# Entry of a delta-rule recurrence in another order: earlier loads of masks and first blocks, second substitution in two parts, transposes between the levels

## The chip, the cores and the metric

The kernel runs on one core of one Trainium2 chip. The metric is the device time of one execution in microseconds (us); the median of three runs of the kernel before is 1517.1 us (1514.38 to 1517.43).

## What is computed

One step of a hybrid layer on 640 tokens (128 of a prompt, 512 of a sample): a SwiGLU, a mixer, a second SwiGLU, with norms and modulation between. The mixer holds the part that the change touches, a gated delta rule run over the tokens in both directions. Cut to what matters:

```python
proj = h @ w_in                                     # 28 column strips of 128, and 16 gate columns
u = _conv3(cc * ch, conv_w); y_conv = cb * u        # strips 16 to 27
q, k, v = split(silu(_conv3(qkv, dn_conv_w)))       # strips 0 to 11; q, k unit norm
# per chunk of tokens, for each of two directions and four heads:
lmat = where(strict, (k * beta) @ k.T * decay, 0)
tmat = triangular_solve(eye + lmat, eye)            # the inverse of a unit triangular matrix
u = tmat @ (v * beta); w = tmat @ (k * beta * exp(gc))
v_new = u - w @ s                                   # step of the recurrence
o = qg @ s + qk @ v_new
s = s * g_last + kg.T @ v_new
```

The kernel cuts the 640 tokens into five chunks of 128. The inverse of each 128 x 128 triangle comes from its 16 x 16 diagonal blocks, which are solved by substitution, and three levels of products that join blocks of 16, 32 and 64.

## The kernel before

Every engine has its own program, written by hand with semaphores. TensorE (PE) multiplies with weights and activations split in a high and a low half. ScalarE (ACT, `split_hi`) and VectorE (DVE, `split_lo`) make the halves of the weights; SyncE (SP) issues nearly all loads. GpSimd (POOL) makes the operands of the recurrence.

While PE does the last strips of the mixer's input product (`n` = 16 to 27), the five chunks are prepared in two directions: ten groups, each with the masked products LT and QK (`products` on PE, `prepare` on DVE), which SP stores to memory (`prep_store`). SP also packs the 16 x 16 diagonal blocks of two chunks at a time (`pack`), DVE solves them (`sub_start`, `sub_rows`, `sub_end`: 15 rows, from 1 x 1 to 15 x 15), and SP stores the solved blocks (`unpack`). The second such batch (chunks 2 and 3) is solved at `n` = 25, ahead of the tenth `prepare`; the third (chunk 4) in pieces between the levels of the second chunk.

Then comes the entry. PE transposes k and v of all five chunks, ten times four transposes into ps0 and ps1 by turns (L739); ACT moves k to `ktok`, DVE moves v to `vtok`. SP loads level masks (`lev`), block mask (`blk`), solved blocks (`rt16`) and LT of the first chunk (`dn_load_t`), then QK (`dn_load_o`), then the start state `Sc`. POOL expands solved blocks into `Tm` and `Rm` (`expand`, L1834) and masks LT into NTa, NTb (`mask`, L1843). A level m on PE is `level_x` (L755) and `level_tr` (L766, L767), each for d = 0 and 1; ACT copies the first one's result to `Xm`, DVE adds the second one's to `Tm` (L1699) and `Rm` (L1703). Behind the three levels stand `v_product` (L787), and with the level-0 product of the next chunk between, `s_product` (L794) and `o_product`. From the second chunk on a `w_product` and two `VD` subtractions stand in level 1. All queues run in the order in which they are written: what stands behind a waiting instruction waits too. In particular SP's program says:

```python
dn_load_t(0)
dn_load_o(0)
sp.wait_ge(tok_tr, 10)        # all ten transposes done: Sc overwrites v's place
... Sc loads ...
for n in range(1, NC):
    dn_load_t(n)              # rt16, LT and ke of chunk n, d = 0 then d = 1
```

## Time and profile before

| | |
|---|---|
| median of three runs | 1517.1 us |
| the profiled execution's own time | 1514.96 us |
| its span in the trace | 1513.1 us |
| PE busy | 1445.8 us (96%) |
| DVE, ACT, POOL busy | 690.1, 401.7, 112.9 us |
| granted TensorE clock, mean | 0.979 of full |

Times in the rows are microseconds from the span's start, durations in microseconds. Between the time of an execution and its span lie 1.9 us outside the trace. A row of a timeline that has xN holds N merged instructions, and its bracket says how long the engine sat idle ahead of it and what ended that; a row without a bracket followed on its engine at once. A product of four heads counts x8, a transpose of four heads x4. The granted clock is 1.00 at 2.4 GHz and 0.50 at 1.2 GHz.

### The profile page before, as it was taken

To read this page: it belongs to the slowest core of one execution; us is meant where nothing else is said; L and a number is where in the kernel's file an instruction comes from. 1 tells how busy PE (TensorE), PEld (TensorE's weight loads), DVE (VectorE), ACT (ScalarE), POOL (GpSimd) and SP (SyncE) were. 2 spreads that over 40 slices of the span, in tenths; PEclk is the share of its full clock that TensorE was granted. 3 is DMA by queue.
4 is the path that set the end of the run, shared out by engine and by line. 5 is a ranking of instruction groups with operands and counts; after the bars stand their busy time and mean duration, and the time that the engine had idled before them with its cause. 6 is when DMAs were issued, how large, how long until landed. Compare 5 with 4: busy or idle time off the path is not lost.

```text
span 1513.1 us, 24131 instructions
## 1 busy us (share of the span) xinstructions
PE 1445.8 (96%) x9932; PEld 1398.4 (92%) x9932; DVE 690.1 (46%) x1203; ACT 401.7 (27%) x596; POOL 112.9 (7%) x92
## 2 busy tenths in 40 slices
PE   5899999999999999999987999899999999999996
PEld 2787899999999999999986999899999999999996
DVE  2433344444323326566476665554444354442222
ACT  3321112122122226553222212232221221222222
POOL 0000000000000000002342664000000000000000
PEclk9899999999999999999998999999999999999998
DMA  9687522222222222222544333021222222222222
GB/s 342 247 297 274 166 67 80 68 73 74 72 77 77 74 72 70 70 57 84 158 135 124 104 91 88 15 84 57 83 69 69 83 69 69 83 63 77 77 67 80
DMA packets 221459, 154.73 MB, mean 102 GB/s; under 512 B 22437, under 2 KB 208206, under 8 KB 217294
## 3 DMA queue, kind: packets, MB, share of 16 engines
q1 hardware_dynamic: 219936, 153.06, 32.7%
q8 instruction: 52, 0.85, 0.2%
q10 hardware_dynamic: 1454, 0.68, 0.2%
q14 instruction: 17, 0.14, 0.0%
HBM read 140.47 MB, written 13.24 MB: 102 GB/s over the span
## 4 chain that ended last, share of the span: by engine, by line
PE 90%; DVE 4%; DMA 1%; ACT 1%; POOL 1%; issue 1%; SPq 1%; ACTq 0%; DVEq 0%; POOLq 0%
PE ps L521 72%; PE ps L883 3%; PE ps L563 2%; PE ps L755 2%; PE ps L767 1%; PE ps L766 1%; PE ps L594 1%; DMA w_raw<-in_w_ffn_in 1%; DVE sub_tmp L1534 1%; PE ps L869 1%; PE ps L802 1%; DVE sub_x L1537 1%; POOL Tm L1834 1%; DVE ss L1610 1%; PE ps L804 1%
## 5 line engine op out<-in xcount | busy, mean ns | idle before, releaser
L521 PE MATMUL ps<-h_hi,w_hi 128*128 128x320 f32 (+1 forms) x1824 | 427.1, 315 | 3.1 <-DVE w_lo L1266 3.1
L521 PE MATMUL ps<-h_lo,w_hi 128*128 128x320 f32 (+1 forms) x1824 | 421.7, 312 | 0.0
L521 PE MATMUL ps<-h_hi,w_lo 128*128 128x320 f32 (+1 forms) x1824 | 420.4, 312 | 0.0
L942 ACT ACTIVATE w_hi<-w_raw 128x1024 fp32r<-128x1024 f32 (+1 forms) x172 | 178.7, 1040 | 808.4 <-PE ps L521 742.9
L521 PEld LDWEIGHTS ps<-h_hi,w_hi 128*128 128x128 f32 x1824 | 310.0, 190 | 17.0 <-issue 12.9
L521 PEld LDWEIGHTS ps<-h_hi,w_lo 128*128 128x128 f32 x1824 | 309.9, 190 | 0.0
L521 PEld LDWEIGHTS ps<-h_lo,w_hi 128*128 128x128 f32 x1824 | 309.2, 190 | 0.0
L1266 DVE TENSOR_TENSOR w_lo<-w_raw,w_hi 128x1024 fp32r<-128x1024 f32 (+1 forms) x172 | 207.9, 1209 | 185.3 <-ACT w_hi L942 181.5
L1336 DVE TENSOR_TENSOR pn<-ps,rinv 128x320 f32<-128x320 f32 (+1 forms) x144 | 64.1, 487 | 274.3 <-PE ps L521 263.5
L521 PE MATMUL ps<-g_hi,w_hi 128*128 128x320 f32 x704 | 160.7, 310 | 0.0
L521 PE MATMUL ps<-g_hi,w_lo 128*128 128x320 f32 x704 | 160.5, 309 | 0.0
L521 PE MATMUL ps<-g_lo,w_hi 128*128 128x320 f32 x704 | 160.5, 309 | 0.0
L521 PEld LDWEIGHTS ps<-g_hi,w_lo 128*128 128x128 f32 x704 | 117.8, 188 | 0.0
L521 PEld LDWEIGHTS ps<-g_hi,w_hi 128*128 128x128 f32 x704 | 117.6, 188 | 0.0
L521 PEld LDWEIGHTS ps<-g_lo,w_hi 128*128 128x128 f32 x704 | 117.5, 188 | 0.0
L1336 DVE TENSOR_TENSOR sa<-ps,rinv 128x320 f32<-128x320 f32 x88 | 39.2, 487 | 133.5 <-PE ps L521 115.1
L1406 DVE SCALAR_TENSOR_TENSOR x<-ps,gate,x 128x128 f32<-128x128 f32 (+2 forms) x72 | 27.2, 434 | 89.8 <-PE ps L521 66.9
L1816 POOL TENSOR_TENSOR DT<-tri,s_g 128x512 f32<-128x512 f32 x10 | 11.3, 1138 | 754.6 <-ACT s_kgs L1093 686.7
L1354 DVE SCALAR_TENSOR_TENSOR pn<-pn,sa 128x128 f32<-128x128 f32 x88 | 44.7, 549 | 4.3 <-ACT sa L1018 1.1
L1171 ACT ACTIVATE Xm<-ps 128x512 f32<-128x512 f32 x30 | 17.9, 597 | 99.3 <-PE ps L755 99.3
L1018 ACT ACTIVATE sa<-sa 128x128 f32<-128x128 f32 x88 | 44.1, 548 | 0.0
L767 PE MATMUL ps<-Rm,Xm 128*128 128x128 f32 x240 | 41.5, 279 | 0.0
(233 smaller groups left out, 1289.2 us busy)
## 6 DMA issues: line engine op xcount, KB each, us to landing
w_raw<-in_w_ffn_in SPq DMA_DIRECT2D x88, 512.0 KB, 3.7
ada_w<-in_w_ada SPq DMA_DIRECT2D x32, 1024.0 KB, 6.5
w_raw<-in_w_ffn_out SPq DMA_DIRECT2D x32, 448.0 KB, 3.5
w_raw<-in_w_mix_in SPq DMA_DIRECT2D x28, 512.0 KB, 3.7
w_raw<-in_w_ffn_out SPq DMA_DIRECT2D x16, 512.0 KB, 3.8
ada_w<-in_w_ada SPq DMA_DIRECT2D x8, 512.0 KB, 4.0
w_raw<-in_w_mix_out SPq DMA_DIRECT2D x8, 512.0 KB, 5.1
d_lt<-LTp SPq DMA_DIRECT2D x10, 256.0 KB, 2.2
```

The costliest lines, as they stand in the source:

```text
L521: last = pe.matmul(to[a_slot][b], w, m[:, k0 + k, part[b]], start=start and k == 0 and n == 0, stop=stop and k == kt - 1 and n == 2)
L563: last = pe.matmul(adap[32 * g:32 * g + 32, 0:width], ccol[:, k, :], ada_w[:, s, g * width:(g + 1) * width], start=k == 0, stop=k == KD - 1)
L755: last = pe.matmul(hs(bank[d][3], h), nt[:, h, :], Tm[d][:, h, :], start=True, stop=True)
L767: last = pe.matmul(hs(bank[d][2], h), Xm[d][:, h, :], R[:, h, :], start=True, stop=True)
L883: last = pe.matmul(acc[s][b], w, m[:, k % 4, PART[b]], start=k == 0 and n == 0, stop=k == KD - 1 and n == 2)
L942: nc.scalar.activation(w_hi[:, slot, 0:kt * P], w_raw[:, slot, 0:kt * P], ACT.Copy).then_inc(hi_ready, 1)
L1018: last = nc.scalar.activation(sa[:, t0:t1], sa[:, t0:t1], ACT.Silu, bias=sa[:, T + g:T + g + 1])
L1171: nc.scalar.activation(flat(Xm[d]), bank[d][3][:, :], ACT.Copy).then_inc(xm_rdy[d], 1)
L1266: nc.vector.tensor_tensor(w_lo[:, slot, 0:kt * P], w_raw[:, slot, 0:kt * P], w_hi[:, slot, 0:kt * P].bitcast(F32), ALU.subtract).then_inc( ...
L1336: last = nc.vector.tensor_tensor(dst[:, PARTW[b]], accw[a_slot][b], rinv[:, PARTW[b]], ALU.mult)
L1354: last = nc.vector.scalar_tensor_tensor(out=dst[:, t0:t1], in0=pn[:, t0:t1], scalar=pn[:, T + g:T + g + 1], in1=other[:, t0:t1], op0=ALU.a ...
L1406: last = nc.vector.scalar_tensor_tensor(out=x[:, j, t0:t0 + b1 - b0], in0=acc[a_slot][bnk][:, b0:b1], scalar=gate[:, m, j, i:i + 1], in1=x ...
```

## The change

- Masks `lev` and `blk` are loaded at strip 18 into the place of `ss`; `rt16` moves there too, so that the first chunk's solved blocks can be loaded (`load_rt`) ahead of the end of the strips.
- On SP `unpack(1)` and `pack(2)` go behind the first chunk's loads.
- On DVE the tenth `prepare` goes ahead of the second substitution, which is cut: rows 1 to 10 ahead of strip 26's work, rows 11 to 15 behind it.
- Transposes are taken chunk by chunk into ps1 (k) and ps5 (v). Those of chunks 0 and 1 stand ahead of the levels, those of chunks 2, 3 and 4 in level 0, 1 and 2 of the first chunk, between `level_x` and `level_tr`.
- The splits of the first two units of the output weights go from ahead of the first chunk's levels into levels 0 and 1 of the second chunk.

```diff
-        lev = sb("lev", [P, 2 * LEVELS, P], F32, at=at_g + 40 * B)
+        lev = sb("lev", [P, 2 * LEVELS, P], F32, at=at_g + 36 * B)
...
@@ SP, inside the loop over strips
+                if n == 18:
+                    sp.wait_ge(qn_rdy, 4)
+                    sp.dma_start(lev[:, :, :], consts[:, C_LEV:C_LEV + 2 * LEVELS * P].rearrange("p (a b) -> p a b", b=P)
+                                 ).then_inc(in_lev, 16)
+                    sp.dma_start(blk[:, :], consts[:, C_BLK:C_BLK + P]).then_inc(in_lev, 16)
@@ SP, behind the loads of w_mo
-            unpack(1)
-            pack(2)
-            sp.wait_ge(y_rdy, 4)
...
+            def load_rt(n, d):
+
+                sp.wait_ge(st_rt[d], 32 * (n + 1))
+                for kind in range(2):
+                    sp.dma_start(rt16[d][:, n % 2, kind, :].rearrange("p (h c) -> p h c", h=HEADS),
+                                 view(d_rt[n, d, kind], [[BS, P], [P * BS, HEADS], [1, BS]])
+                                 ).then_inc(in_rt[n % 2][d], 16)
+
+            for d in range(2):
+                load_rt(0, d)
             sp.wait_ge(mm_done, U_MO)
...
             dn_load_t(0)
             dn_load_o(0)
+            unpack(1)
+            pack(2)
             sp.wait_ge(tok_tr, 10)
@@ PE
+            def tokens(t):
...
+                for isv in range(2):
+                    if t > 0:
+                        pe.wait_ge((tok_evA, tok_evB)[isv], t)
+                    for h in range(HEADS):
+                        last = pe.transpose(ps[1 + 4 * isv][:, h * P:h * P + P],
+                                            qkv[:, (8 if isv else 4) + h, t * P:t * P + P], ident[:, :])
+                    last.then_inc(tok_tr, 1)
+
+            tokens(0)
+            tokens(1)
...
+                        if n < 0:
+                            tokens(2 + m)
                         for d in range(2):
                             level_tr(n + 1, d, m)
@@ ACT, in the levels
+                        if n < 0:
+                            tok(2 + m)
+                        if n == 0 and m < 2:
+                            split_hi(U_MO + m, m, KD, U_MO // 2)
@@ DVE, inside the loop over strips
                 if 0 <= n - PREP0 - 2 < GROUPS_DN:
                     prepare(*divmod(n - PREP0 - 2, 2))
+                if n == PREP0 + 11:
+                    sub_start(1)
+                    sub_rows(BS - 2, 5)
...
-                if n == PREP0 + 10:
-                    sub_start(1)
-                    sub_rows(BS - 2, 0)
+                if n == PREP0 + 11:
+                    sub_rows(4, 0)
                     sub_end()
@@ DVE, in the levels
+                        if n < 0:
+                            tok(2 + m)
...
                         i = 3 * n + m
+                        if 0 <= i < 2:
+                            split_lo(U_MO + i, i, KD)
@@ POOL
             pool.wait_ge(mm_done, U_MO)
+            pool.wait_ge(tok_tr, 1)
...
+                for d in range(2):
+                    mask(n, d, 2)
                 if n == 0:
                     pool.wait_ge(tok_evA, NC)
-                for d in range(2):
-                    mask(n, d, 2)
+                    pool.wait_ge(y_rdy, 4)
```

How this moves instructions is shown on SP first, from the first chunk's loads to those of the second. Before (rt_0 and LT_140 are of direction 0, rt_1 and LT_141 of direction 1):

```order
L460 DMA rt_0_96<-d_rt 128x4x16 [waits st_rt0,mm_done]
L460 DMA rt_0_96<-d_rt 128x4x16
L468 DMA LT_140<-d_lt 128x4x128 [waits st_lt0]
L460 DMA rt_1_97<-d_rt 128x4x16 [waits st_rt1]
L460 DMA rt_1_97<-d_rt 128x4x16
L468 DMA LT_141<-d_lt 128x4x128 [waits st_lt1]
L480 DMA QK_134<-d_qk 128x512 [waits st_qk0]
L480 DMA QK_135<-d_qk 128x512 [waits st_qk1]
L488 DMA Sc_158<-in_state_dn_fwd 128x4x128 [waits tok_tr]
L488 DMA Sc_159<-in_state_dn_bwd 128x4x128
L460 DMA rt_0_96<-d_rt 128x4x16 [waits st_rt0]
L460 DMA rt_0_96<-d_rt 128x4x16
```

And of the change (L454 is the load of solved blocks, L487 that of QK, L412 a store of solved blocks, L403 a pack, L497 the load of the start state, which waits for the tenth transpose):

```order
L487 DMA QK_134<-d_qk 128x512 [waits st_qk0]
L487 DMA QK_135<-d_qk 128x512 [waits st_qk1]
L412 DMA d_rt<-sub_x 32x256 [waits solved]
L412 DMA d_rt<-sub_xt 32x256 x2
L412 DMA d_rt<-sub_x 32x256 x2
L412 DMA d_rt<-sub_xt 32x256 x2
L412 DMA d_rt<-sub_x 32x256
L403 DMA sub_u<-d_lt 32x16x16 [waits st_lt0,solved]
L403 DMA sub_u<-d_lt 32x16x16 [waits st_lt1]
L497 DMA Sc_158<-in_state_dn_fwd 128x4x128 [waits tok_tr]
L497 DMA Sc_159<-in_state_dn_bwd 128x4x128
L454 DMA rt_0_96<-d_rt 128x4x16 [waits st_rt0]
```

The first chunk's loads now stand ahead of the stores of the second substitution and the pack of the third, and the loads of the second chunk, as before, behind Sc.

On DVE, in the second chunk's level 1 and behind it, there stood before:

```order
L1699 TENSOR_TENSOR Tm_133<-Tm_133,ps 128x512 [waits tr_mm1]
L1703 TENSOR_TENSOR Rm_1_147<-Rm_1_147,ps 128x512 [waits rr_rdy1]
L1710 TENSOR_TENSOR VD_152<-vtok,ps 128x512 [waits w_mm0]
L1710 TENSOR_TENSOR VD_153<-vtok,ps 128x512 [waits w_mm1]
L1534 TENSOR_TENSOR sub_tmp<-sub_n,sub_x 128x4x4
L1537 TENSOR_REDUCE sub_x<-sub_tmp 128x4 [waits dve_step]
L1534 TENSOR_TENSOR sub_tmp<-sub_n,sub_x 128x5x5 [waits dve_step]
L1537 TENSOR_REDUCE sub_x<-sub_tmp 128x5 [waits dve_step]
L1534 TENSOR_TENSOR sub_tmp<-sub_n,sub_x 128x6x6 [waits dve_step]
L1537 TENSOR_REDUCE sub_x<-sub_tmp 128x6 [waits dve_step]
L1703 TENSOR_TENSOR Rm_0_146<-Rm_0_146,ps 128x512 [waits rr_rdy0,tr_mm0,dve_step]
L1703 TENSOR_TENSOR Rm_1_147<-Rm_1_147,ps 128x512 [waits rr_rdy1,tr_mm1]
```

And now, with the same operations under new line numbers (L1734 is `VD`, L1286 the low half of the weights, L1554 and L1557 the substitution's rows):

```order
L1727 TENSOR_TENSOR Rm_1_147<-Rm_1_147,ps 128x512 [waits rr_rdy1]
L1734 TENSOR_TENSOR VD_152<-vtok,ps 128x512 [waits w_mm0]
L1734 TENSOR_TENSOR VD_153<-vtok,ps 128x512 [waits w_mm1]
L1286 TENSOR_TENSOR w_lo<-w_raw,w_hi 128x1024 [waits hi_ready]
L1554 TENSOR_TENSOR sub_tmp<-sub_n,sub_x 128x4x4
L1557 TENSOR_REDUCE sub_x<-sub_tmp 128x4 [waits dve_step]
L1554 TENSOR_TENSOR sub_tmp<-sub_n,sub_x 128x5x5 [waits dve_step]
L1557 TENSOR_REDUCE sub_x<-sub_tmp 128x5 [waits dve_step]
L1554 TENSOR_TENSOR sub_tmp<-sub_n,sub_x 128x6x6 [waits dve_step]
L1557 TENSOR_REDUCE sub_x<-sub_tmp 128x6 [waits dve_step]
L1727 TENSOR_TENSOR Rm_0_146<-Rm_0_146,ps 128x512 [waits rr_rdy0,tr_mm0,dve_step]
L1727 TENSOR_TENSOR Rm_1_147<-Rm_1_147,ps 128x512 [waits rr_rdy1,tr_mm1]
```

One `w_lo` now stands between `VD` and the fourth row of the third substitution, ahead of the two additions to Rm (L1727). The other one stands in the same way ahead of that substitution's start.

On PE, at the first chunk's levels, the change has (L750 is a transpose, L769 `level_x`, L780 `level_tr`):

```order
L750 MATMUL ps1<-ident_66,qkv_77 128x128 [waits tok_evA]
L750 MATMUL ps1<-ident_66,qkv_77 128x128 x3
L750 MATMUL ps5<-ident_66,qkv_77 128x128 [waits tok_evB]
L750 MATMUL ps5<-ident_66,qkv_77 128x128 x3
L769 MATMUL ps3<-Tm0_132,NTa0_128 128x128 [waits qk_rdy1,lt_rdy1,nt_rdy0,qk_rdy0,t_rdy0,lt_rdy0,acc_free1]
L769 MATMUL ps3<-Tm0_132,NTa0_128 128x128 x3
L769 MATMUL ps7<-Tm1_133,NTa1_129 128x128 [waits t_rdy1,nt_rdy1]
L769 MATMUL ps7<-Tm1_133,NTa1_129 128x128 x3
L750 MATMUL ps1<-ident_66,qkv_77 128x128 [waits tok_evA]
L750 MATMUL ps1<-ident_66,qkv_77 128x128 x3
L750 MATMUL ps5<-ident_66,qkv_77 128x128 [waits tok_evB]
L750 MATMUL ps5<-ident_66,qkv_77 128x128 x3
```

Before, no transpose stood there, and all of them ahead of the first of these products. Now ps5, the place of v, is free for chunk 1 only when DVE has moved chunk 0's v (tok_evB).

## Rows read from the trace of the kernel before


**Rows 1.** The page: the span, and part 1, busy time of each engine.

```profile
span 1513.1 us, 24131 instructions
...
PE 1445.8 (96%) x9932; PEld 1398.4 (92%) x9932; DVE 690.1 (46%) x1203; ACT 401.7 (27%) x596; POOL 112.9 (7%) x92
```

**Rows 2.** Timeline of PE, 804 to 850: start, us, engine, line, operation, [idle before, releaser].

```profile
809.27 1.03 PE L739 MATMUL ps<-ident,qkv 128*128 128x128 f32 x8
...
826.38 2.05 PE L755 MATMUL ps<-Tm,NTa 128*128 128x128 f32 x8 [5.58 <-POOL NTa L1843]
...
835.05 2.12 PE L755 MATMUL ps<-Tm,NTb 128*128 128x128 f32 x16
...
840.58 2.12 PE L755 MATMUL ps<-Tm,NTa 128*128 128x128 f32 x16
...
844.38 2.10 PE L787 MATMUL ps<-vtok,Rm 128*128 128x128 f32 x16
846.32 1.95 PE L755 MATMUL ps<-Tm,NTb 128*128 128x128 f32 x16
```

**Rows 3.** Timeline of DVE, 740 to 890: the last two strips and the entry.

```profile
795.46 0.41 DVE L1523 TENSOR_TENSOR sub_n<-sub_u,sub_mask 64x256 f32<-64x256 f32 x1
...
801.71 0.38 DVE L1534 TENSOR_TENSOR sub_tmp<-sub_n,sub_x 128x121 f32<-128x121 f32 x1
...
806.34 1.12 DVE L1506 SCALAR_TENSOR_TENSOR LTp<-ps,s_beta,DT 128x128 f32<-128x128 f32 x4
...
807.97 0.89 DVE L1336 TENSOR_TENSOR pn<-ps,rinv 128x320 f32<-128x320 f32 x2
...
812.50 0.89 DVE L1336 TENSOR_TENSOR pn<-ps,rinv 128x320 f32<-128x320 f32 x2
...
814.36 0.69 DVE L1631 COPY vtok<-ps 128x512 f32<-128x512 f32 x1
```

**Rows 4.** Timeline of ACT in the same stretch, at the last strips.

```profile
795.10 1.12 ACT L1107 ACTIVATE DT<-ps,s_ngc 128x128 f32<-128x128 f32 x4
```

**Rows 5.** Timeline of POOL in the same stretch: entry and second chunk.

```profile
821.68 2.24 POOL L1834 TENSOR_TENSOR Tm<-rt,blk 128x512 f32<-128x512 f32 x1 [28.05 <-DMA rt<-d_rt]
...
845.46 1.28 POOL L1843 TENSOR_TENSOR NTb<-LT,lev 128x512 f32<-128x512 f32 x1
```

**Rows 6.** Timeline of SP's queue in the same stretch: issues for the second chunk.

```profile
822.15 0.43 SPq L488 DMA_DIRECT2D Sc<-in_state_dn_fwd  x1
...
836.98 0.98 SPq L460 DMA_DIRECT2D rt<-d_rt  x2
...
838.55 0.50 SPq L472 DMA_DIRECT2D ke<-d_ke  x1
```

**Rows 7.** DMA issues by line, 740 to 890: KB each, median us to landing.

```profile
ke<-d_ke SPq DMA_DIRECT2D x6, 256.0 KB, 3.5
...
rt<-d_rt SPq DMA_DIRECT2D x16, 32.0 KB, 3.0
```

**Rows 8.** Windows: busy us of each engine, granted TensorE clock, DMA share, GB/s.

```profile
827.00:830.00 3.00, 2.81 (x13) 2.52 (x13) 0.00 (x0) 0.60 (x1) 3.00 (x4) 0.50 0.16 26
833.00:836.00 3.00, 3.00 (x28) 2.92 (x27) 2.04 (x4) 0.00 (x0) 3.00 (x4) 1.00 0.08 20
```

**Rows 9.** Timeline of DVE: the same step at 708.85 and at 773.77.

```profile
708.85 1.01 DVE L1354 SCALAR_TENSOR_TENSOR uu<-pn,cc 128x128 f32<-128x128 f32 x2
...
773.77 3.03 DVE L1354 SCALAR_TENSOR_TENSOR uu<-pn,cc 128x128 f32<-128x128 f32 x2
```

**Rows 10.** Timeline of DVE, inside the second chunk's levels.

```profile
859.27 0.69 DVE L1699 TENSOR_TENSOR Tm<-Tm,ps 128x512 f32<-128x512 f32 x1
...
863.81 1.29 DVE L1534 TENSOR_TENSOR sub_tmp<-sub_n,sub_x 128x25 f32<-128x25 f32 x1
```

**Rows 11.** Timeline of PE: value products and level product of the third chunk.

```profile
866.58 2.05 PE L787 MATMUL ps<-VD,Rm 128*128 128x128 f32 x16 [0.21 <-DVE Rm L1703]
...
870.89 1.16 PE L755 MATMUL ps<-Tm,NTa 128*128 128x128 f32 x8 [1.37 <-POOL NTa L1843]
```

More of the change, by code:

```diff
@@ L184, in hybrid_layer @@
         identb = sb("identb", [P, P], BF16, at=at_g + 43 * B + 1536)
-        lev = sb("lev", [P, 2 * LEVELS, P], F32, at=at_g + 40 * B)
-        blk = sb("blk", [P, P], F32, at=at_g + 40 * B + 3072)
-        rt16 = [sb(f"rt16_{d}", [P, 2, 2, HEADS * BS], F32, at=at_g + 40 * B + 3584 + 1024 * d) for d in range(2)]
+        lev = sb("lev", [P, 2 * LEVELS, P], F32, at=at_g + 36 * B)
+        blk = sb("blk", [P, P], F32, at=at_g + 36 * B + 3072)
+        rt16 = [sb(f"rt16_{d}", [P, 2, 2, HEADS * BS], F32, at=at_g + 36 * B + 3584 + 1024 * d) for d in range(2)]
         gsm = {}
@@ L209, in hybrid_layer @@
                for i, name in enumerate(("u", "n", "x", "xt", "tmp", "mask"))}
-        spots = [at_h + 2048 * i for i in range(20)] + [at_g + 36 * B + 2048 * i for i in range(5)] + \
+        spots = [at_h + 2048 * i for i in range(20)] + [at_g + 40 * B + 2048 * i for i in range(5)] + \
                 [at_g + 32 * B + 6144 + 2048 * i for i in range(2)] + [at_g + 8 * B + 2048 * i for i in range(5)]
@@ L457, in dn_load_t @@
                         sp.wait_ge(rr_rdy[d], 4 * (n - 2) + 1)
-                    sp.wait_ge(st_rt[d], 32 * (n + 1))
-                    for kind in range(2):
-                        sp.dma_start(rt16[d][:, n % 2, kind, :].rearrange("p (h c) -> p h c", h=HEADS),
-                                     view(d_rt[n, d, kind], [[BS, P], [P * BS, HEADS], [1, BS]])
-                                     ).then_inc(in_rt[n % 2][d], 16)
+                    if n > 0:
+                        load_rt(n, d)
                     if n > 0:
@@ L728, in _ @@
                     row(*divmod(g + 1, 2))
-            for n in range(10):
-                t, isv = divmod(n, 2)
-                if n == 0:
+            def tokens(t):
+                if t == 0:
                     pe.wait_ge(qs_rdy, 12)
-                if n < 2:
                     acc_wait(A_MO // 2, 0)
-                else:
-                    pe.wait_ge((tok_evA, tok_evB)[n % 2], n // 2)
-                for h in range(HEADS):
-                    last = pe.transpose(ps[n % 2][:, h * P:h * P + P],
-                                        qkv[:, (8 if isv else 4) + h, t * P:t * P + P], ident[:, :])
-                last.then_inc(tok_tr, 1)
+                    for d in range(2):
+                        pe.wait_ge(dt_rdy[d], NC)
+                for isv in range(2):
[7 more added lines that the diff above has]
+            tokens(1)
             acc_wait(A_MO // 2, 1)
-            pe.wait_ge(tok_evA, 5)
-            pe.wait_ge(tok_evB, 5)
+            for d in range(2):
+                pe.wait_ge(lt_rdy[d], NC)
+                pe.wait_ge(qk_rdy[d], NC)
             bank = [[ps[4 * d + i] for i in range(4)] for d in range(2)]
@@ L834, in _ @@
             for n in range(-1, NC):
+                if n == 0:
+                    pe.wait_ge(tok_evA, NC)
+                    pe.wait_ge(tok_evB, NC)
                 if n >= 0:
@@ L1154, in tok @@
                         act.wait_ge(st_qk[d], 16 * (3 * NC - 2))
-                nc.scalar.activation(ktok[:, t, :], ps[0][:, :], ACT.Copy).then_inc(tok_evA, 1)
-            for t in range(NC):
-                tok(t)
-            for j in range(2):
-                split_hi(U_MO + j, j, KD, U_MO // 2)
+                nc.scalar.activation(ktok[:, t, :], ps[1][:, :], ACT.Copy).then_inc(tok_evA, 1)
+            tok(0)
+            tok(1)
             bank = [[ps[4 * d + i] for i in range(4)] for d in range(2)]
@@ L1618, in _, with tok @@
                     sub_end()
-                if n == PREP0 + 10:
-                    sub_start(1)
-                    sub_rows(BS - 2, 0)
+                if n == PREP0 + 11:
+                    sub_rows(4, 0)
                     sub_end()
-            for t in range(NC):
+            def tok(t):
                 dve.wait_ge(tok_tr, 2 * t + 2)
@@ L1630, in _ @@
                         dve.wait_ge(st_qk[d], 16 * (3 * NC - 2))
-                nc.vector.tensor_copy(vtok[:, t, :], ps[1][:, :]).then_inc(tok_evB, 1)
-            for j in range(2):
-                split_lo(U_MO + j, j, KD)
+                nc.vector.tensor_copy(vtok[:, t, :], ps[5][:, :]).then_inc(tok_evB, 1)
+            tok(0)
+            tok(1)
             bank = [[ps[4 * d + i] for i in range(4)] for d in range(2)]
@@ L1859, in _ @@
                     mask(n, d, 1)
+                for d in range(2):
+                    mask(n, d, 2)
                 if n == 0:
                     pool.wait_ge(tok_evA, NC)
-                for d in range(2):
-                    mask(n, d, 2)
+                    pool.wait_ge(y_rdy, 4)
                 for d in range(2):
```

5 lines of the change are left out of this document (1 added, 4 removed).

## Prediction, made blind

> **What bounds the kernel now.** I read the page first: PE is busy for 96% of a span of 1513.1 us [rows 1], so the whole can move only where PE waits. The change touches one such place, the entry of the recurrence, so next I read PE's timeline from 804 on. The reader is to see three things in it [rows 2]. The transposes begin at 809.27; two groups of four cost 1.03 us together when nothing holds them. The first level product starts only at 826.38, after 5.58 us idle, and the releaser is POOL's mask. From there to 846.32 no row has a bracket: level 1 begins at 835.05, level 2 at 840.58, the value products at 844.38, each as soon as PE is free. So 17.1 us of entry are mostly waiting, and what follows is PE's own work. POOL's rows say why it is late: its first expansion runs at 821.68, after 28.05 us of waiting for the load of solved blocks [rows 5]. DVE's rows show what stands ahead of that: the second substitution from 795.46, the tenth group's products at 806.34, two strips at 807.97 and 812.50, the first v at 814.36 [rows 3].
>
> **The entry, step by step.** On DVE the tenth group now goes first. Its exponentials end at 796.2 [rows 4]; its products take 807.97 - 806.34 = 1.6 us [rows 3], so they end at 798.0 instead of 808.0. SP's stores follow early and nothing waits for them any more. Rows 1 to 10 of the substitution take 801.71 - 795.46 = 6.25, to 804.3. Strip 26 takes 812.50 - 807.97 = 4.5, to 808.8. Rows 11 to 15 take 806.34 - 801.71 = 4.6, to 813.4. The last strip takes 814.36 - 812.50 = 1.9. So chunk 0's v would be moved at 815.3, 0.9 later than now. POOL starts when four transposes are done, about 809.8, 12 us earlier than now, as masks and solved blocks are long there.
>
> Here the two engines meet. The same DVE step of two instructions took 1.01 us at 708.85 and 3.03 us at 773.77, beside POOL's products [rows 9]; a DVE product of 25 elements took 1.29 us when POOL's expansion ran [rows 10]. Both read two tensors in SBUF, and each meeting costs up to one POOL instruction, some 1.0 us. Behind 809.8 DVE has five or six such instructions (rows 13 to 15, the copy, the last strip's two sums). None met costs 0, all met 6 us; I take four meetings, 4 us, as the lone case of two sums had two meetings. So chunk 0's v is moved at 819.3. That matters through a new wait: PE may write chunk 1's v into ps5 only then, and this stands ahead of the first level product. With the copy and four transposes the product starts at 820.7, 5.7 us ahead of 826.38.
>
> The stretch to level 1 was 835.05 - 826.38 = 8.7 us [rows 2], at half clock at first: the granted clock was 0.50 from 827 to 830 and 1.00 from 833 [rows 8]. PE will again have idled, from 811.3 to 819.4, so I keep the half clock. Eight transposes are added; they let the clock rise while they run, so I charge 0.4 and not 0.9: level 1 at 829.8, 5.3 early. Levels 1 and 2 had no idle, so their transposes cost their full 0.9 each: level 2 at 836.2, value products at 840.9, 3.5 early. That would be the gain.
>
> A sentence on how rows and a page are read together: POOL's first expansion before took 2.24 us, not 1.27 [rows 5], and both heavy DMA traffic and DVE's weight splits ran beside it. If DMA traffic were the cause, no meetings would need to be counted. The Trainium skill, SBUF — State Buffer, section "SBUF: two separate sides", says that DMA ports and engine ports can't contend, but that VectorE, with two SBUF inputs, and GpSimd lock a shared port pair for a whole instruction; by that rule splits next to expansions cost both, by the other reading the sum below would be about 5 us smaller. By that rule, the trace agrees: 1.29 us for 25 elements.
>
> **Where the gain goes.** SP holds the start state and, behind it, all loads of the second chunk until the tenth transpose. Now this ends at 820.8, and they are issued from 822.15 on [rows 6], 19 us ahead of need. After the change the tenth transpose stands in level 2: 836.2 + 2.0 for its level product + 0.9 = 839.1. Behind it: Sc twice, 1.0 us; then for each direction two loads of solved blocks and LT, 838.55 - 836.98 = 1.6, and ke 0.5 [rows 6]. The second load for direction 0 is issued at 840.6 and lands 3.0 later [rows 7], at 843.6; ke of direction 0, issued at 841.7, lands 3.5 later at 845.2; ke of direction 1, issued at 843.8, lands at 847.3. POOL needs 1.25 per instruction: expansion 843.7 to 845.0, mask to 846.4, expansion to 847.7, mask to 848.9. Today that mask is done at 845.46 + 1.28 = 846.7 [rows 5], and PE comes for it at 846.32 + 0.9 = 847.2 [rows 2]. So here the kernel is 1.7 us late instead of 3.5 early. Besides, PE has idled from 842.8 to 846.4, and the product it then does may run at half clock (bounds: 0 and, if the four state and output products too, 3); I take 0.8. Place of this: +2.5.
>
> **The moved splits.** Ahead of the first chunk they cost PE nothing, as it waited for POOL. In the second chunk's level 0 a split (1.15 us, half of a merged pair) pushes the addition to Tm that now starts at 859.27 without idle [rows 10]; 1.8 us of `w_product` stand between that and the product that needs it, so this one is hidden. The second stands between `VD` and substitution rows 4 to 6. The value products at 866.58 waited 0.21 us for the Rm additions behind those rows [rows 11]: no cover. It costs 1.15, plus meetings: today one of the three rows met POOL [rows 10]; shifted later, the split and all three can, 0 to 3 more, and rows 7 to 9 likewise. Against it stands slack: the third chunk's product waited 1.37 us for POOL anyway [rows 11]. Bounds 0 and 6; I take 1.15 + 2 + 1.2 - 1.4 = 3.0, nearer the row with one meeting in three. Later chunks repeat what they did, so nothing is given back.
>
> **Sum.** +2.5 + 3.0 = +5.5 us. The profiled execution's own 1514.96 (span 1513.1 and 1.9 around it) becomes 1520.5. It lay 2.1 us under the median of 1517.1, so I predict 1522.6. What a measurement can tell from no change is 0.2%, 3.0 us.
>
> **Rivals.** *Gain kept (faster), 0.08.* The second chunk's operands come in time. It decides at the tenth transpose: at 837.4 or sooner POOL's mask is done by 847.2, and at about 834 the 3.5 us of gain are whole. For it: POOL could start 12 us earlier. Against it: my sum has 839.1, and needs none of the four meetings to reach 835. If so and the splits are hidden, 1517.1 - 3.5 = 1513.6.
>
> *Splits hidden, 0.15.* Only the late loads remain: +2.5, 1519.6. For it: 1.37 us slack at the third chunk. Against: the value products had 0.21 us idle on DVE already.
>
> *No lock, 0.08.* DVE and POOL don't hold each other: v at 815.3, tenth transpose at 835.8, mask 1.6 early, clock +0.8, split +1.15: 1517.4. Against: rows 9 and 10.
>
> *Compound, 0.15.* Every DVE product of the second chunk's levels 1 and 2 meets POOL, the value products wait for over 4 us, and PE does them at half clock: +9, 1526.1.
>
> *Forecast, 0.54.*
>
> The change does what it says; there is no rival in which the order is not as written, as all queues are in order.
>
> **How the numbers follow.** Slower by over 0.2%, above 1520.1: the forecast (0.53 of its 0.54) and the compound, 0.68. Within: 0.15 + 0.08 + 0.01 = 0.24. Faster: 0.08. The range leaves out the gain kept below and the far end of the compound above: 1516.5 to 1526.5. The likeliest case's own range is 1520 to 1525.
>
> **What would show it.** First level product near 820.7, level 1 near 829.8, value products near 841. The tenth transpose near 839, and POOL's first expansion of the second chunk released by the load of solved blocks, not by PE. A bracket of 2 to 4 us on PE ahead of the second chunk's level-0 products. DVE's small products at about 1.2 us beside POOL's in 810 to 819 and 866 to 878, and value products of the second chunk waiting for Rm by some 3 us. I am wrong if the load of solved blocks lands ahead of 841, or if DVE reaches the Rm additions without such long rows.

## The result, and the profile after

Before: 1517.43 us (median of 7, 1514.38 to 1519.84). Changed: 1522.78 us (median of 7, 1521.25 to 1525.44). Ratio 1.0039, 95% interval 1.0027 to 1.005: 5.9 us slower by the ratio, 5.35 by the medians, and "no change" lies outside the interval. A second series of the changed kernel, below, gave 1.003 (1.0017 to 1.0042). The profiled execution of the changed kernel took 1522.59 us. Its page, the rows that answer to [rows 1]:

```profile
span 1520.2 us, 24134 instructions
...
PE 1447.9 (95%) x9932; PEld 1401.1 (92%) x9932; DVE 694.7 (46%) x1203; ACT 401.2 (26%) x596; POOL 112.8 (7%) x92
```

The work is the same to 2 us on PE; the span is 7.1 us longer. The timeline of PE (start, us, engine, line, operation, idle before and its releaser) answers to [rows 2]; L750 is the transposes, L769 `level_x`, L801 `v_product`, L808 `s_product`:

```profile
811.29 1.03 PE L750 MATMUL ps<-ident,qkv 128*128 128x128 f32 x8
812.58 0.66 PE L750 MATMUL ps<-ident,qkv 128*128 128x128 f32 x4 [0.25 <-ACT ktok L1174]
821.06 1.11 PE L750 MATMUL ps<-ident,qkv 128*128 128x128 f32 x4 [7.83 <-DVE vtok L1653]
821.97 3.53 PE L769 MATMUL ps<-Tm,NTa 128*128 128x128 f32 x16
...
829.78 2.12 PE L769 MATMUL ps<-Tm,NTb 128*128 128x128 f32 x16
...
836.19 2.12 PE L769 MATMUL ps<-Tm,NTa 128*128 128x128 f32 x16
838.15 1.04 PE L750 MATMUL ps<-ident,qkv 128*128 128x128 f32 x8
...
840.95 2.02 PE L801 MATMUL ps<-vtok,Rm 128*128 128x128 f32 x16
847.57 2.08 PE L769 MATMUL ps<-Tm,NTb 128*128 128x128 f32 x8 [4.59 <-POOL NTb L1870]
850.00 2.08 PE L769 MATMUL ps<-Tm,NTb 128*128 128x128 f32 x8 [0.36 <-POOL NTb L1870]
851.87 1.40 PE L808 MATMUL ps<-VN,kg 128*128 128x128 f32 x8
```

The first transposes stand at 811.29, not at 809.27. In the profiled executions of the kernels below this row stood anywhere from 809.22 to 811.26, at 810.08 in a second one of the changed kernel, and one and the same kernel (7 below) had it at 811.26 in one execution and at 809.88 in another. So I take most of the 2.02 us for how this execution ran. Whether some of it belongs to the change is not settled: the two traces with the old order have 809.27 and 809.87, the twelve with the new one 810.42 on average. I count from the first transpose of each trace. Then the first level product comes 6.4 us earlier than before (10.7 us behind it instead of 17.1) and the value products 5.4 us earlier (29.7 for 35.1). That is a gain, and it is gone eleven us later: the bracket of 4.59 us stands where [rows 2] has none, and the state products come 1.7 us later (40.6 for 38.8). SP's queue and POOL in that stretch, the answers to [rows 6] and [rows 5]:

```profile
839.22 0.40 SPq L497 DMA_DIRECT2D Sc<-in_state_dn_fwd  x1
...
840.21 1.05 SPq L454 DMA_DIRECT2D rt<-d_rt  x2
...
842.07 0.50 SPq L479 DMA_DIRECT2D ke<-d_ke  x1
```

```profile
844.52 1.25 POOL L1861 TENSOR_TENSOR Tm<-rt,blk 128x512 f32<-128x512 f32 x1 [2.98 <-DMA rt<-d_rt]
846.25 1.26 POOL L1870 TENSOR_TENSOR NTb<-LT,lev 128x512 f32<-128x512 f32 x1 [0.47 <-DMA ke<-d_ke]
...
848.68 1.26 POOL L1870 TENSOR_TENSOR NTb<-LT,lev 128x512 f32<-128x512 f32 x1
```

SP starts on the second chunk's loads 1 us behind the tenth transpose's end (838.15 + 1.04 = 839.19), POOL idles for the solved blocks and then for ke, issued at 842.07 and used at 846.25. The last mask is done at 849.94, and PE starts on it at 850.00.

Inside the second chunk, DVE's rows answer to [rows 10], and PE's to [rows 11]:

```profile
868.03 2.21 DVE L1286 TENSOR_TENSOR w_lo<-w_raw,w_hi 128x1024 fp32r<-128x1024 f32 x1
870.16 1.25 DVE L1554 TENSOR_TENSOR sub_tmp<-sub_n,sub_x 128x16 f32<-128x16 f32 x1
...
871.65 0.99 DVE L1554 TENSOR_TENSOR sub_tmp<-sub_n,sub_x 128x25 f32<-128x25 f32 x1
...
873.37 1.29 DVE L1727 TENSOR_TENSOR Rm<-Rm,ps 128x512 f32<-128x512 f32 x2
```

```profile
874.11 3.78 PE L801 MATMUL ps<-VD,Rm 128*128 128x128 f32 x16 [3.63 <-DVE Rm L1727]
877.68 3.01 PE L769 MATMUL ps<-Tm,NTa 128*128 128x128 f32 x16
880.53 1.06 PE L808 MATMUL ps<-VN,kg 128*128 128x128 f32 x8
```

The split, and two meetings with POOL behind it (small products that took about 1 us longer than alone), hold the additions to Rm for which the value products wait 3.63 us, 0.21 before. They then take 3.78 us instead of 2.05. The windows (busy us of each engine, granted clock, DMA share, GB/s) say that both waits are followed by the clock's lower level, as in [rows 8]:

```profile
845.00:850.00 5.00, 2.08 (x8) 1.78 (x9) 0.00 (x0) 0.32 (x1) 4.53 (x5) 0.58 0.41 117
...
874.00:880.00 6.00, 5.89 (x28) 5.89 (x29) 5.77 (x10) 0.37 (x1) 5.84 (x6) 0.51 0.00 0
```

From the first transpose, the value products of the second chunk are 5.5 us late and its state products 6.6; later chunks keep this. At the end of the recurrence PE's small products of squares take 2.84 us where they took 4.03 before, so some is given back.

### The profile page after: what moved, and what is told of

The parts are those of the page before. It is cut to its first block, busy times and chain, and to the rows that moved or that the text cites. A ratio compares the mean times of both kernels' runs of the same rounds, so it can differ in the third digit from the quotient of the medians.

```text
span 1520.2 us, 24134 instructions
## 1 busy us (share of the span) xinstructions
PE 1447.9 (95%) x9932; PEld 1401.1 (92%) x9932; DVE 694.7 (46%) x1203; ACT 401.2 (26%) x596; POOL 112.8 (7%) x92
## 4 chain that ended last, share of the span: by engine, by line
PE 89%; DVE 4%; issue 2%; POOL 2%; DMA 1%; ACT 1%; ACTq 0%; SPq 0%; DVEq 0%; POOLq 0%
PE ps L530 72%; PE ps L902 3%; PE ps L572 2%; PE ps L769 1%; PE ps L603 1%; PE ps L781 1%; DMA w_raw<-in_w_ffn_in 1%; PE ps L780 1%; DVE ss L1633 1%; PE ps L888 1%; DVE sub_tmp L1554 1%; PE ps L816 1%; DVE w_lo L1286 1%; PE ps L683 1%; PE ps L684 1%
## 5 line engine op out<-in xcount | busy, mean ns | idle before, releaser
L1286 DVE TENSOR_TENSOR w_lo<-w_raw,w_hi 128x1024 fp32r<-128x1024 f32 (+1 forms) x172 | 207.5, 1207 | 186.7 <-ACT w_hi L961 183.1
L1356 DVE TENSOR_TENSOR sa<-ps,rinv 128x320 f32<-128x320 f32 x88 | 39.2, 487 | 134.5 <-PE ps L530 115.1
```

The source lines that it names most:

```text
L1286: nc.vector.tensor_tensor(w_lo[:, slot, 0:kt * P], w_raw[:, slot, 0:kt * P], w_hi[:, slot, 0:kt * P].bitcast(F32), ALU.subtract).then_inc( ...
L1356: last = nc.vector.tensor_tensor(dst[:, PARTW[b]], accw[a_slot][b], rinv[:, PARTW[b]], ALU.mult)
```

## The experiments

Every kernel was timed in turns with the kernel before, in three series (the second on another chip), in which the kernel before had medians of 1517.2 (kernels 1 to 4), 1516.5 (5 to 8, without the repeat) and 1517.4 us (the changed kernel again, 7 again, 9 and 10). The table has the median, the ratio to the kernel before with its 95% interval, and from the profiled execution of each how many us behind its own first transposes four things began: the first level product, the value products of the first chunk, its state products, the value products of the second chunk; and the squares at the end of the recurrence. Differences of ratios between kernels carry some 2 us of uncertainty. Each column is one execution: the two of the changed kernel lie 0.6 us apart at most, the two of kernel 7 lie 0.7 apart, but 1.9 at the squares.

| kernel | median | ratio (interval) | level | value | state | value 2 | squares |
|---|---|---|---|---|---|---|---|
| before | 1517.2 | 1 | 17.1 | 35.1 | 38.8 | 57.3 | 137.9 |
| changed | 1522.8 | 1.0039 (1.0027, 1.005) | 10.7 | 29.7 | 40.6 | 62.8 | 144.4 |
| changed, again | 1521.6 | 1.003 (1.0017, 1.0042) | 10.7 | 29.5 | 40.0 | 62.3 | 144.1 |
| 1 splits back | 1517.3 | 1.0003 (0.999, 1.0016) | 10.7 | 29.5 | 40.1 | 60.6 | 141.0 |
| 2 loads ahead | 1516.3 | 0.9994 (0.9984, 1.0005) | 10.7 | 29.4 | 36.0 | 57.8 | 138.5 |
| 3 both | 1512.7 | 0.9975 (0.9966, 0.9983) | 10.7 | 29.3 | 35.8 | 54.3 | 134.2 |
| 4 before, splits moved | 1516.8 | 1.0001 (0.9991, 1.0012) | 15.4 | 32.7 | 36.4 | 58.3 | 138.5 |
| 5 = 3, POOL held back | 1517.3 | 1.0002 (0.9992, 1.0012) | 11.6 | 33.0 | 40.4 | 59.6 | 138.3 |
| 6 = 3, second part late | 1517.0 | 1.0005 (0.9993, 1.0018) | 4.5 | 32.1 | 39.5 | 58.5 | 136.9 |
| 7 = 3, kg behind | 1507.6 | 0.9944 (0.9928, 0.996) | 10.7 | 30.0 | 33.6 | 52.1 | 132.0 |
| 7 again | 1508.1 | 0.9944 (0.9926, 0.9962) | 10.7 | 29.3 | 32.9 | 51.4 | 130.1 |
| 8 = 6 and 7 | 1512.4 | 0.9965 (0.9951, 0.9978) | 4.5 | 32.5 | 36.1 | 54.6 | 135.1 |
| 9 = 7, transposes ahead | 1512.5 | 0.9971 (0.9957, 0.9986) | 15.5 | 31.1 | 34.8 | 53.7 | 134.5 |
| 10 = 8, splits in a gap | 1507.2 | 0.9937 (0.992, 0.9954) | 4.6 | 25.7 | 29.4 | 49.4 | 128.2 |

**1. The moved splits, put back into the changed kernel.**

```diff
+            for j in range(2):                       # DVE, behind tok(0), tok(1)
+                split_lo(U_MO + j, j, KD)            # ACT: split_hi in the same place
-                        if 0 <= i < 2:               # DVE, levels 0 and 1 of the second chunk; ACT likewise
-                            split_lo(U_MO + i, i, KD)
```

> The changed kernel, with both halves of the two splits of the output weight (units 0 and 1) put back right behind the first two token copies, ahead of the first chunk's levels, as the kernel before had them. Forecast's theory: the splits inside levels 0 and 1 of the second chunk cost 3.0 us by the sum and 3.8 us by the two traces (value products of the second chunk 5.5 us late where its second-chunk level 0 was 1.7 late), so this kernel is 3 to 4 us faster than the changed one and 1.4 to 2.4 us slower than the kernel before (ratio 1.001 to 1.0016); the value products of the second chunk come about 2 us behind those of before, not 5.5. Rival (the splits stand in idle time and the lateness comes from the late loads alone): the same time as the changed kernel, ratio 1.0035 or more. A second rival: back in the old place the splits delay the first chunk's levels by their own length and the second chunk's loads with them, and nothing is won.

Measured: 1517.25 us; the value products of the second chunk wait 0.21 us again, as in [rows 11]. PE's timeline:

```profile
871.40 2.05 PE L801 MATMUL ps<-VD,Rm 128*128 128x128 f32 x16 [0.21 <-DVE Rm L1729]
```

By the trace 3.5 us are won at the squares, by the times 4 to 5.5; the profiled execution, 1521.80, was one of the slowest of this kernel's twelve (1513.29 to 1522.14). The second chunk's value products come 3.3 us behind those of before, where some 2 were expected, and its state products 3.7 us ahead of the changed kernel's. The whole comes out even with before, where 1.4 to 2.4 us slower were expected. The first level product and the value products of the first chunk don't move: in their old place the splits are hidden. The rival of hidden splits at the new place falls, and so does the second rival.

**2. The second chunk's loads ahead of the tenth transpose.**

```diff
             pack(2)
+            dn_load_t(1)
             sp.wait_ge(tok_tr, 10)
...
             for n in range(1, NC):
-                dn_load_t(n)
+                if n > 1:
+                    dn_load_t(n)
```

> The changed kernel, with the second chunk's loads (rt, LT and ke of both directions) issued by SP ahead of its wait for the tenth transpose and of the state loads. Forecast's theory: POOL's first expansion of the second chunk starts behind kg at about 841.5 instead of 844.5 and its masked products do not wait for ke any more, so that the second chunk's first level starts 3 to 4 us earlier and the program ends 3 to 4 us earlier than the changed kernel: ratio to before 1.0010 to 1.0020. Rival (another wait of the second chunk, the splits or VectorE's queue, ends as late as the loads did): the end moves by less than 1 us, ratio above 1.003. Second rival: with the loads ahead the transfers of the state land later and the first state products wait for them.

Measured: 1516.27 us. POOL goes from kg straight on, PE waits 1.07 and 1.29 us instead of 4.59 and 0.36, and the second bracket stays:

```profile
840.59 1.26 POOL L1863 TENSOR_TENSOR Tm<-rt,blk 128x512 f32<-128x512 f32 x1
841.82 1.26 POOL L1872 TENSOR_TENSOR NTb<-LT,lev 128x512 f32<-128x512 f32 x1
```

```profile
843.13 1.16 PE L771 MATMUL ps<-Tm,NTb 128*128 128x128 f32 x8 [1.07 <-POOL NTb L1872]
...
868.46 3.67 PE L803 MATMUL ps<-VD,Rm 128*128 128x128 f32 x16 [3.63 <-DVE Rm L1729]
```

The state products come 4.6 us earlier than in the changed kernel (36.0 for 40.6) and the squares 5.9. I had expected 3 to 4, and that is when PE gets its operands: 3.8 us earlier. The rest is the clock: the level product takes 1.16 us for a direction instead of 2.08, where PE has stood still for 1.07 us ahead of it and not for 4.59, and further on the level product behind the value products takes 1.95 us instead of 3.01. By the times this edit alone takes away the loss. The rivals fall.

**3. Both.**

> The changed kernel with both edits: the two splits back ahead of the levels, and the second chunk's loads ahead of the tenth transpose. Forecast's theory, if the two costs add: 6 to 8 us faster than the changed kernel, so 1 to 3 us faster than the kernel before (ratio 0.998 to 0.9995), the 3.5 us that the first chunk gained now being partly kept. Rival (they hide one another, since one wait behind both ends last): no more than 4 us faster than the changed kernel, ratio 1.001 or more. If the whole gain of the first chunk (5.45 us by the traces) is kept, the ratio is 0.9965.

Measured: 1512.73 us, better than the 6 to 8 us that were expected: 10 us faster than the changed kernel and 3.8 faster than before. By the squares the two edits alone win 3.5 and 5.9, together 10.2: they add, as far as one trace of each can tell. Of the first chunk's gain of 5.4 us, 3.0 now reach the state products (35.8 for 38.8), and 3.7 the squares.

**4. The kernel before, with only the splits moved.**

> The kernel before with one part of the change alone: both halves of the two splits of the output weight moved from behind the token copies into levels 0 and 1 of the second chunk, at the same places as in the changed kernel. Forecast's theory: the first chunk's levels start earlier by little (VectorE and ScalarE no longer split ahead of them, at most 2 us, and POOL's first expansions no longer meet the VectorE splits), while the second chunk's reciprocal of the lower work waits for the second split: 1 to 3 us slower than before (ratio 1.0007 to 1.002). Rival (splits are hidden at the new place): the same or up to 2 us faster than before.

Measured: 1516.77 us, no difference where 1 to 3 us slower were expected. The rival has the number and not the cause, as two things cancel. PE's timeline:

```profile
825.29 2.05 PE L755 MATMUL ps<-Tm,NTa 128*128 128x128 f32 x8 [3.65 <-POOL NTa L1841]
...
868.16 3.78 PE L787 MATMUL ps<-VD,Rm 128*128 128x128 f32 x16 [3.62 <-DVE Rm L1699]
```

The second chunk's value products wait 3.62 us, as in the changed kernel. The first chunk's operands come 1.7 us earlier, and its value products 2.4, since POOL's first expansion, at 822.57, takes 1.25 us where it took 2.24 beside the splits [rows 5]. My claim that the splits cost nothing in their old place was thus wrong of the kernel before: they cost 2.4 us by way of POOL. It holds in the changed kernel, where POOL is done with what is urgent when they run.

**5. POOL held back, in the kernel with both edits.**

```diff
-            pool.wait_ge(tok_tr, 1)
+            pool.wait_ge(tok_tr, 4)
```

> The kernel with both edits, with GpSimd's first expansions and masks held back until the fourth group of transposes (two pairs) instead of the first, so that they no longer run beside VectorE's second part of the substitution. What it tells apart: whether the two engines lengthen one another's instructions. Theory: VectorE's product of 169 elements takes 0.46 instead of 1.45 us, the one of 225 elements 0.55 instead of 1.11, the copy of 256 elements 0.38 instead of 0.90 and the two yc shifts 1.01 instead of 2.11, so that the first token copy starts 3 to 3.7 us earlier; GpSimd then starts 5 us later and the first level product 1 to 2.5 us later; the end 1 to 2 us later than with both edits (ratio 0.998 to 0.999). Rival (the long instructions are not due to GpSimd): the rows keep their lengths, and the whole comes 5 us later.

DVE's rows in the changed kernel, beside POOL (the kernel with both edits has the same lengths to 0.02 us), and here, alone:

```profile
812.25 1.45 DVE L1554 TENSOR_TENSOR sub_tmp<-sub_n,sub_x 128x169 f32<-128x169 f32 x1
...
815.01 1.10 DVE L1554 TENSOR_TENSOR sub_tmp<-sub_n,sub_x 128x225 f32<-128x225 f32 x1
...
816.56 0.90 DVE L1560 COPY sub_xt<-sub_x 128x256 f32<-128x256 f32 x1
...
818.29 2.11 DVE L1374 SCALAR_TENSOR_TENSOR yc<-pn,cv 128x128 f32<-128x128 f32 x2
```

```profile
811.45 0.45 DVE L1556 TENSOR_TENSOR sub_tmp<-sub_n,sub_x 128x169 f32<-128x169 f32 x1
...
813.21 0.55 DVE L1556 TENSOR_TENSOR sub_tmp<-sub_n,sub_x 128x225 f32<-128x225 f32 x1
...
814.21 0.38 DVE L1562 COPY sub_xt<-sub_x 128x256 f32<-128x256 f32 x1
...
815.42 1.01 DVE L1376 SCALAR_TENSOR_TENSOR yc<-pn,cv 128x128 f32<-128x128 f32 x2
```

Nothing but POOL's start was moved. Four rows lose 1.00, 0.55, 0.52 and 1.10 us, 3.2 in all, as the theory said: the meetings are real, and PE's wait for the first v falls from 7.8 to 4.6 us. Yet the end is 4.6 us later (4.1 at the squares), more than the 1 to 2 expected. POOL, started at 818.44, now meets the splits: its first mask takes 2.25 and its next expansion 2.24 us, as in [rows 5]:

```profile
818.44 1.26 POOL L1863 TENSOR_TENSOR Tm<-rt,blk 128x512 f32<-128x512 f32 x1 [23.55 <-PE ps L752]
819.65 2.25 POOL L1872 TENSOR_TENSOR NTa<-LT,lev 128x512 f32<-128x512 f32 x1
821.86 2.24 POOL L1863 TENSOR_TENSOR Tm<-rt,blk 128x512 f32<-128x512 f32 x1
```

So keeping the two apart in one place moved the meeting to a worse one.

**6. The second part of the substitution behind the first two v copies.**

```diff
-                if n == PREP0 + 11:
-                    sub_rows(4, 0)
-                    sub_end()
...
             tok(0)
             tok(1)
+            sub_rows(4, 0)
+            sub_end()
```

> The kernel with both edits (splits back, loads ahead), with the second part of the second substitution moved on VectorE from ahead of the first two token copies to behind them, so that TensorE's second pair of transposes does not wait 7.8 us for the copy of the v tokens. VectorE has hardly an idle moment between 809 and 827 in that kernel, and it has to do the rows, the two splits and the copies before it can add the first level's products. Theory: the first level product starts up to 3 us earlier, but VectorE's queue gives it back at its first additions, 0 to 1.5 us are won (ratio to before 0.9965 to 0.9975). Rival: PE's wait was the bound of the entry, 3 us are won (0.9955). Opposite rival: the second chunk's blocks reach memory some 7 us later and the second chunk waits for them: 1 us or more lost (0.998 or above).

Measured: 1516.98 us, a loss of 4.3 by the times and 2.7 at the squares. PE and DVE:

```profile
814.83 1.13 PE L771 MATMUL ps<-Tm,NTa 128*128 128x128 f32 x8 [0.24 <-POOL NTa L1871]
...
828.99 3.75 PE L771 MATMUL ps<-Tm,NTb 128*128 128x128 f32 x16 [5.32 <-issue]
```

```profile
823.19 4.50 DVE L1288 TENSOR_TENSOR w_lo<-w_raw,w_hi 128x1024 fp32r<-128x1024 f32 x2
...
828.21 0.67 DVE L1726 TENSOR_TENSOR Tm<-Tm,ps 128x512 f32<-128x512 f32 x1
```

The 7.8 us wait for v is gone, the first level product starts 6 us sooner, and nothing is won: DVE reaches the first addition only at 828.21, PE stands ahead of level 1 and does it at the lower clock, 3.75 us for 2.12. The profile names no releaser for that wait of 5.32 us; the product starts 0.11 us behind the end of the addition (828.21 + 0.67). The longest bracket on PE wasn't the bound; DVE's queue was, as experiment 10 shows. The theory had named the queue, but not that it would cost more than it gave back, by way of the clock. The opposite rival has the number and not the cause: POOL expands the second chunk's blocks right behind kg, without waiting for them.

**7. kg behind the second chunk's first expansions and masks.**

```diff
                     expand(Tm[d], n, d, 1).then_inc(t_rdy[d], 1)
                     mask(n, d, 0)
+                if n == 1:
+                    pool.wait_ge(tok_evA, NC)
+                    pool.wait_ge(y_rdy, 4)
+                    keys(0)
...
                     mask(n, d, 2)
-                if n == 0:
-                    pool.wait_ge(tok_evA, NC)
-                    pool.wait_ge(y_rdy, 4)
...
+                if n > 0:
+                    keys(n)
```

`keys(n)` holds the two kg products of chunk n, which stood at the last of these places for every chunk.

> The kernel with both edits (splits back, loads ahead), with GpSimd's two kg products of the first chunk moved from ahead of the second chunk's first expansions and masks to behind them. The last wait of that kernel's second chunk is TensorE's for NTb of the two directions (1.07 and 1.29 us), behind kg (2.04 us), which itself waited 12.6 us for the last copy of the k tokens. Theory: the second chunk's level 0 starts right behind the value products, about 1 us earlier for the first direction and 2 us for the second, and the state products wait for kg instead: 0.5 to 2 us are won (ratio 0.9962 to 0.9972). Rival: kg ends at the same time as NTb did, and the state products start as late as now: no change, 0.9975.

Measured: 1507.60 us, and again:

> The kernel with both edits and kg behind the second chunk's expansions, once more, for more runs: its first series had six of them, 1506.7 to 1513.3. Expected if that was no accident: ratio 0.9935 to 0.996.

1508.12 us, 0.9944 both times: 5 us on top of the kernel with both edits, where 0.5 to 2 were expected. In the PE timeline of the second execution (and of the first) no bracket is left from the value products to the state products:

```profile
841.00 1.95 PE L771 MATMUL ps<-Tm,NTb 128*128 128x128 f32 x16
842.78 1.06 PE L810 MATMUL ps<-VN,kg 128*128 128x128 f32 x8
```

The state products gain 2.2 and 2.9 us in the two profiled executions, about the two brackets of 2.36, and the squares 2.2 and 4.1; the first of the two, 1513.29, was the slowest of its series. The rest of the second execution's 4.1 us stands at the third chunk's value products, first in kernel 3, then here:

```profile
890.75 3.46 PE L803 MATMUL ps<-VD,Rm 128*128 128x128 f32 x16 [1.87 <-DVE Rm L1731]
```

```profile
888.27 2.05 PE L803 MATMUL ps<-VD,Rm 128*128 128x128 f32 x16 [1.83 <-DVE Rm L1731]
```

The wait is the same and the clock is not. In the first execution the same product took 3.38 us behind 1.93, so this part comes and goes between executions of one kernel. How often it does so in either kernel, and so how much of the 5 us it is, stays open.

**8. Both of the last two.**

> The kernel with both edits, with both the second part of the substitution behind the first two token copies and the kg products behind the second chunk's first expansions. Theory: the two gains add if each took the wait that ended last in its own place: 1 to 3 us faster than with both edits alone (ratio 0.9955 to 0.997). Rival: one of the two loses what the other wins, 0.997 or above.

Measured: 1512.42 us, 0.9965: in the forecast's range, but not for its reason. The two don't add: kg still wins 4.6 us over kernel 6, and the late part still loses 4.8 against kernel 7. That is the rival's cause.

**The changed kernel again**, in the same series as the last two kernels:

> The changed kernel itself, unedited, in one series with the best kernel so far, so that the two are compared directly and the size of the change has a second interval. Expected: again 1.0027 to 1.005 of before, about 1522.5 us.

Measured: 1521.56 us, 1.003 (1.0017 to 1.0042), at the lower end of the first interval: the loss is 4.1 to 5.9 us.

**9. Kernel 7 with all transposes ahead of the levels.**

> The kernel with both edits and kg behind, with the last three pairs of transposes and their copies taken back from between the levels to ahead of the first level, as before the change, and everything else left. It shows what transposes between levels are worth by themselves. Three more pairs of transposes, each waiting for the copy of the one before, took 1.9 us a pair in the kernel before (from 815.10 to 820.80), and TensorE's pairs cost 0.88 us each between the levels. Theory: the first level product starts 5 to 6 us later and each level then ends 0.9 us earlier, 2.5 to 3.5 us are lost (ratio to before 0.996 to 0.997). Rival: VectorE's splits and GpSimd's masks end the entry anyway, no more than 1 us is lost (0.995).

Measured: 1512.53 us, 4.4 later than kernel 7 in the same series, which is also what the squares say against its second execution (134.5 for 130.1); against the first, 132.0, they say 2.5. So in these surroundings the transposes between levels are by themselves worth 2.5 to 4.4 us, at or somewhat above the 2.5 to 3.5 expected. Against the second execution the value products of the first chunk come 1.8 us later and those of the second 2.3; of the rest, 1.1 is that the third chunk's value products ran at the lower clock (3.19 us for 2.05), which they did in kernel 7's first execution too, and 1.0 is open.

**10. The late part, with DVE's splits moved into the gap behind VN.**

```diff
-            for j in range(2):                       # DVE, behind sub_end
-                split_lo(U_MO + j, j, KD)
+                    if n == 0:                       # behind VN of the first chunk
+                        for j in range(2):
+                            split_lo(U_MO + j, j, KD)
```

> The kernel with both edits and kg behind, with the second part of the substitution behind the first two token copies as tried before, and VectorE's half of the two splits moved from behind it into the gap between the first chunk's VN and the copy of its state, where VectorE idles 1.99 us and then 1.7 us more before its next addition. Theory: what the late second part lost was VectorE's queue ahead of level 0 (its first addition at 828.2 with the splits ahead of it), and without the splits this addition comes 3 to 4 us earlier; the splits (4.4 us) overrun the gap by 1 us; 1.5 to 3 us faster than with both edits and kg behind (ratio 0.9925 to 0.994). Rival: level 1 product or the gap's overrun takes it, no gain or a loss (0.9945 or above).

DVE's rows:

```profile
822.82 0.67 DVE L1726 TENSOR_TENSOR Tm<-Tm,ps 128x512 f32<-128x512 f32 x1
...
837.63 4.23 DVE L1288 TENSOR_TENSOR w_lo<-w_raw,w_hi 128x1024 fp32r<-128x1024 f32 x2
```

The first addition comes 13.6 us behind the first transposes instead of 17.8 in kernel 6, and value and state products 3.5 us earlier than in kernel 7. At the second chunk's value products 1.5 of them are gone: PE waits 0.86 us for a DVE copy behind the splits, and 0.62 instead of 0.21 for Rm. Measured: 1507.23 us, 0.9937, against 0.9944 for kernel 7: by the traces 1.9 us faster, by the times not told apart. It has the lowest median here, in its own series 14 us ahead of the changed kernel and 10 ahead of the one before.

## Why the prediction was right, and where it wasn't

The time, 1522.6 for 1522.8, and the sign were right, and the two causes named as forecast are the two that experiments 1 to 3 took away with the loss. Several terms were off, in ways that cancel.

- **The entry.** First level product: 5.7 us early forecast, 6.4 measured. Value products: 3.5 forecast, 5.4 measured. The four meetings were all there and cost 3.2 us (experiment 5) for the 4 charged; and the stretch from the first level product to level 1 took 7.8 us, not 9.1, as the level-0 transforms behind the added transposes ran at the full clock from the first (rows of 0.39 us, where before some took 0.63).
- **The late loads.** The mechanism holds, the size was off and so was the point at which I said it decides. Taken back by 2.02 us, the tenth transpose ends at 837.17, 1.9 ahead of my 839.1, and below the 837.4 from which the rival "gain kept" should have won. It didn't: the last mask, taken back, ends at 847.9, 0.7 behind the 847.2 at which PE came for it before. From the tenth transpose to the last mask I had 9.8 us and the trace has 849.94 - 839.19 = 10.75: ke took 4.2 us from issue to use, for the median of 3.5 that I read over a longer stretch [rows 7]. With the lower clock of the next point the place came to +1.7 at the state products, for +2.5.
- **"19 us ahead of need".** That reading of [rows 6] was wrong but for the first direction's solved blocks. LT and ke wait for POOL's last masks of the first chunk, and SP's queue of the kernel before has them here:

```profile
834.72 0.36 SPq L468 DMA_DIRECT2D LT<-d_lt  x1
835.12 1.81 SPq L472 DMA_DIRECT2D ke<-d_ke  x1
```

  The second direction's loads follow to 838.55 [rows 6]. POOL used them at 843.01 to 845.46, 7 to 8 us behind their issue. The sum didn't use the 19 us.
- **The half clock ahead of it.** Charged 0.8; the second direction's product and the first state product took 0.9 and 0.3 more than at the full clock, 1.3.
- **The moved splits.** +3.0 forecast. The value products lost 3.8 us more (5.5 less 1.7), the state products behind them 4.9, since the wait of 3.63 also brought the lower clock, a term that I had kept only for the "compound" rival. By experiment 1, 3.5 at the end. The second split took 2.21 us instead of 1.22, two of the three products behind it 1.25 and 0.99, and the next three 0.99 to 1.26 each: more meetings than charged.
- **"Ahead of the first chunk they cost nothing".** Wrong of the kernel before (experiment 4). It did no harm to the sum, as the entry was worked out anew.
- **Rivals.** Gain kept: wrong, though its condition was met. Splits hidden: shown wrong by experiments 1 and 3. No lock: shown wrong by experiment 5. Compound: half of it came, the wait of nearly 4 us and the lower clock; what the rest of the chain gave back kept the total at the forecast's.

The sum was 2.5 + 3.0 = 5.5. The steps missed on both sides of it. The traces have 1.7 + 4.9 = 6.6 at the second chunk's state products, and 5.3 at the end of the squares, where the kernel before had its own stretch at the lower clock. That the total agrees to 0.2 us is luck, to the extent of these offsets.

The rule of the Trainium skill that was weighed, in SBUF — State Buffer, section "SBUF: two separate sides", is that GpSimd and VectorE, where VectorE reads two SBUF inputs or copies in its 2-port mode, lock a shared port pair for a whole instruction, while DMA traffic can't slow either. By that rule, the trace agrees: with POOL away the same four DVE rows lost 3.2 us.

## What to carry to other kernels

When a step is moved later in one engine's program, look at every other queue that waits for its semaphore: here one wait on the tenth transpose, which only the two state loads need, held the eight loads behind them too, and issuing those one line earlier turned a loss of 5 us into none. A moved piece of filler work is free only in a gap that is long enough. Where two engines lengthen each other's instructions, read its price beside that other engine's work, and check what it cost where it was. And the longest wait on the busiest engine need not be the bound: taking one of 7.8 us away lost 4 us, until the queue behind it was emptied too.

## What the runs showed of the hardware

- Meetings of DVE and POOL lengthened DVE's instructions by up to 1.1 us, whatever their size, where one of POOL's takes 1.26: a product of 16 elements took 1.25 us beside POOL and 0.18 without, a copy of 256 f32 elements, with one input, 0.90 and 0.38. Reductions (0.17 to 0.39 us) and additions that read one operand from PSUM (0.69, pairs 1.28) kept their lengths beside POOL. POOL pays too: 2.25 for 1.26 us beside the splits. Holding POOL back, with nothing else changed, gave the lengths back (experiment 5).
- ke (256 KB) was used 4.2 us after its issue behind five others within 3 us; the median over the longer stretch before was 3.5.
- The lower clock is a second price of a wait on PE, in these two places a third to a half of it: behind the wait of 3.63 us in the changed kernel the value products took 3.78 us for 2.05, behind that of 5.32 in kernel 6 the level products 3.75 for 2.12. It is not sure to be paid: two executions of kernel 7 have waits of 1.93 and 1.83 us at one place, and the product behind took 3.38 us in the one and 2.05 in the other.
